# Reordering the opening of a sample in the second phase of a hybrid-decoder kernel

## The diff under test

1. The query is no longer spread by DVE, PE and DVE. POOL stores the queries in DRAM once (`query_dram`); a DMA that reads one row into all 128 partitions of `qb` brings each sample's query: from POOL's queue in the first phase (`load_query`), from SP's in the second (entry `Q` of the new list). DVE waits for it in `new_query`. The load waits until all key slots of the sample before are used.
2. PE's `d_close` is gone in both phases; the last value quad of a sample ends the sum (`stop`), and DVE's `d_close` waits for `v_used`.
3. Second phase, DVE: key slot 0 stands between the query and `d_max_all`, `head_norm` between `d_close` and `d_subtract`; `d_weights` moves behind `forget`.
4. Second phase, PE: `d_sum` moves behind the fourth projection; the wait for `d_lread` moves behind level 0, the one for `d_row` stays, that for `d_end` is gone.
5. Second phase, SP: opening tiles use `ORDER_BQ`, with `turned_x` ahead of position 13.
6. In the first tile of the second phase DVE's waits for POOL's masks stand later.

```diff
-ORDER_OPEN = "K0 V0 V1 K1 K2 K3 K4 V2 V3 K5 K6 V4 V5 K7 V6 V7".split()
 ORDER_B = "K0 V0 V1 V2 V3 K1 K2 K3 K4 K5 K6 V4 V5 K7 V6 V7".split()
+ORDER_BQ = "K0 V0 V1 Q K1 V2 V3 K2 V4 V5 K3 K4 K5 V6 V7 K6 K7".split()
...
 PE value_quad:
-                                   start=False, stop=False, skip_group_check=True)
+                                   start=False, stop=(s == 6 and it % 4 == 3), skip_group_check=True)
...
 PE filler, first phase:
                     if opens:
-                        a_query(g)
-                        if g >= 2:
-                            d_close(g)
                         a_max_spread(g)
...
 PE opening_front:
                 project_half(n, 1, 1, rows)
-                d_query(k)
-                d_close(k)
                 project_half(n, 0, 0, rows)
...
                 value_quad(n + NT, 0, k)
-                d_sum(k)
-                pe.wait_ge(d_lread, k - 3)
                 pe.wait_ge(d_row, k - 3)
-                if k < NS:
-                    pe.wait_ge(d_end, k - 3)
...
 PE b_tile:
                 project(n, (2,))
+                pe.wait_ge(qT_ev, n + 1)
+                if t % 4 == 0:
+                    d_sum(g)
                 pe.wait_ge(g_ev, n + 1)
...
+                    if l == 0 and t % 4 == 0:
+                        pe.wait_ge(d_lread, g - 3)
...
 DVE, first phase:
-            def a_query_out(k):
+            def new_query(k):
+
                 if k >= 2:
                     ve.wait_ge(pst_ready, 4 * (k - 1))
-                ve.wait_ge(pw_full, pw.done(("dq", k)))
-                ve.tensor_copy(qb[:, :], Pw).then_inc(pw_free, 1)
-                ve.wait_ge(pw_free, pw.done(("dq", k)))
+                ve.wait_ge(query_in[k // 4], 16 * (k % 4 + 1))
...
 DVE b_tile:
                 if opening:
-                    d_front(g)
+                    d_max(g)
+                    new_query(g)
+                    key_slot(it, 0, g)
+                    d_max_all(g)
+                    d_close(g)
+                else:
+                    key_slot(it, 0, g)
+                if not first:
+                    head_norm(ycat[:, 0:G], PO[:, :], ssR, t, gwB, rs, yB)
+                if opening:
+                    d_subtract(g)
+                    d_close_out(g)
...
                 if opening:
-                    d_back(g)
+                    d_sum(g)
...
                 forget(P)
+                if opening:
+                    d_weights(g)
...
 POOL:
+            def load_query(k):
+
+                need(pool, k_used, after(32 * k, TWO_FREE) if k else 0)
+                pool.dma_start(qb[:, :], query_dram[16 + k:17 + k, :].partition_broadcast(P).rearrange("p a d -> p (a d)")).then_inc(query_in[0], 16)
...
             for t in range(NT):
+                if t and t % 4 == 0:
+                    load_query(t // 4)
                 value_pages(t, 0)
...
 SP:
+                    if slot == "Q":
+                        k = it // 4
+                        sp.wait_ge(k_used, after(32 * k, TWO_FREE))
...
-                slots(t + NT, ORDER_B, lambda: turned_x(t + 2) if t + 2 <= NT else None, 11)
+                slots(t + NT, ORDER_B if t % 4 else ORDER_BQ, lambda: turned_x(t + 2) if t + 2 <= NT else None, 11 if t % 4 else 13)
```

More of the change, by code:

```diff
@@ L521, in own_row @@
                 return pick[:, TR - 1 - NMETA - b:2 * TR - 1 - NMETA - b]
-            def d_close(k):
-                for j in range(4):
-                    mm = pe.matmul(PD[32 * j:32 * j + HC, :], zero8[0:TR, :], vX[0:TR, :], start=False, stop=True,
-                                   skip_group_check=True)
-                mm.then_inc(d_v1, 1)
             def d_open(k):
@@ L921, in _ @@
             project(n, (2,), TR)
+            pe.wait_ge(qT_ev, n + 1)
+            d_sum(8)
             pe.wait_ge(v_ev, n + 1)
@@ L936, in _ @@
                 if l == 0:
+                    pe.wait_ge(d_lread, 5)
                     pe.wait_ge(ya_load, 16 * NT)
@@ L980, in _ @@
                 value_quad(2 * NT + 3, s, 8)
-            d_close(9)
             pe.wait_ge(d_om, 8)
@@ L1734, in d_weights @@
                 link(ve.tensor_tensor(c, c, sgn[:, :], ALU.mult))
-            def d_front(k):
-                d_query(k)
-                d_max(k)
-                d_query_out(k)
-                d_max_all(k)
-                d_close(k, min(k + 1, NS))
-                d_subtract(k)
-                d_close_out(k)
-            def d_back(k):
-                d_sum(k)
-                d_weights(k)
             def forget(cols):
@@ L1785, in b_tile @@
                     ve.wait_ge(k_st, 32 + 16 * NT)
-                    ve.wait_ge(b_made, 2)
-                    ve.wait_ge(m_made, 43)
-                key_slot(it, 0, g)
-                if not first:
-                    head_norm(ycat[:, 0:G], PO[:, :], ssR, t, gwB, rs, yB)
                 ve.wait_ge(proj, 4 * n + 1)
@@ L1802, in b_tile @@
                 forget(P)
+                if opening:
+                    d_weights(g)
+                if first:
+                    ve.wait_ge(b_made, 2)
+                    ve.wait_ge(m_made, 43)
                 if not opening:
@@ L1858, in _ @@
                     b_tile(4 * (g - 4) + r, g)
-            d_front(8)
             n = NT
+            d_max(8)
+            d_max_all(8)
+            d_close(8)
             head_norm(ycat[:, 0:G], PO[:, :], ssR, NT, gwB, rs, yB)
+            d_subtract(8)
+            d_close_out(8)
             ve.wait_ge(proj, 4 * n + 1)
@@ L1866, in _ @@
             last.then_inc(k_ev, 1)
-            d_back(8)
+            d_sum(8)
             gate(n, gwB[0:TR, :], hgw, TR)
@@ L1875, in _ @@
             forget(TR)
+            d_weights(8)
             ve.wait_ge(kf, NT + 1)
```

45 lines of the change are left out of this document (15 added, 30 removed).

## The program it belongs to

```python
xn = rms_norm(h, norm_w[l])
proj = jnp.einsum('btd,de->bte', xn, w_in[l])
rq, rf, ri, rg, aq, ak, av, ag = jnp.split(proj, ...)
...
# group 1: HGRN2, a gated linear recurrence, chunkwise exact
S_new = exp(b_last) * S + einsum('bhsc,bhsv->bhcv', k * exp(b_last - b), v)
o_rec = rms_norm(o_rec, hgrn_norm_w[l]) * silu(rg)
# group 2: differential attention over the prompt, or over 8192 cached positions per sample
p = softmax(where(mask, q . k * scale, -inf))
a = p[:, :, 0] - lam * p[:, :, 1]
o_att = rms_norm(einsum('bhqk,bkhv->bqhv', a, vf), subln_w[l]) * (1 - lam_init) * silu(ag)
# both
out = jnp.einsum('bte,ed->btd', concatenate([y_rec, y_att]), w_out[l])
return h + out, S_new, k_new, v_new
```

## The kernel as it stood

| | us |
|---|---|
| median of 3 timed runs | 2168.37 |
| the three runs | 2165.95, 2168.37, 5661.98 |
| profiled execution | 2155.72 |
| its span, first to last instruction | 2154.1 |
| PE busy in it | 1960.8 (91%) |
| DVE busy | 1624.2 (75%) |
| ACT busy | 521.7 (24%) |
| POOL busy | 228.1 (11%) |
| mean granted TensorE clock | 0.951 of full |

### Profiler output for the unedited kernel

The page is one execution under the profiler, slowest core; times in us unless marked ns, Lnnn a source line. Parts: engine busy times, 40 slices in busy tenths (PEclk is TensorE's granted clock), DMA queues, the critical chain, the costliest instruction groups (busy, mean ns, idle before and its releaser), DMA issues.

```text
span 2154.1 us, 31882 instructions
## 1 busy us (share of the span) xinstructions
PE 1960.8 (91%) x9722; PEld 1204.2 (56%) x9722; DVE 1624.2 (75%) x3480; ACT 521.7 (24%) x1290; POOL 228.1 (11%) x443
## 2 busy tenths in 40 slices
PE   7899899997988888996779999999989999999887
PEld 4445445543444445553456776677657776677543
DVE  3688768766777787777677886888878886888852
ACT  2233333333433333443301111111111111111110
POOL 1000122111111111111030000000000000000020
PEclk9999999989999999998988999999999999999968
DMA  6354566634444334454255554555535553555563
GB/s 232 113 169 150 163 197 209 199 118 130 161 154 147 108 123 140 149 205 168 91 198 177 177 188 137 189 184 183 182 128 193 190 185 114 186 186 183 174 221 119
DMA packets 165760, 356.56 MB, mean 166 GB/s; under 512 B 21040, under 2 KB 25920, under 8 KB 165600
## 3 DMA queue, kind: packets, MB, share of 16 engines
q1 hardware_dynamic: 131536, 240.41, 34.3%
q0 software_dynamic: 34064, 114.19, 15.9%
HBM read 322.52 MB, written 32.00 MB: 165 GB/s over the span
## 4 chain that ended last, share of the span: by engine, by line
PE 40%; DVE 7%; ACT 2%; SPq 2%; issue 1%; DMA 1%; DVEq 0%; ACTq 0%
PE PS L755 17%; PE PS L839 9%; PE PD L515 3%; PE PS L876 2%; DVE Kt L1379 1%; DVE sc L1384 1%; SPq L2117 1%; DMA Vt<-in_cache_v_dram 1%; PE PS L956 1%; PE PO L896 1%; PE PS L902 1%; PE PO L897 1%; PE PT L770 1%; PE PS L914 1%; PE PT L889 0%
## 5 line engine op out<-in xcount | busy, mean ns | idle before, releaser
L412 PE MATMUL PT<-W,xT 128*128 128x512 f32 x960 | 438.3, 605 | 1.2 <-ACT xT L1016 1.1
L1379 DVE TENSOR_TENSOR Kt<-Kt,qb 128x1024 f32<-128x1024 f32 x256 | 311.9, 1219 | 23.9 <-DMA Kt<-in_cache_k_dram 23.2
L1384 DVE TENSOR_REDUCE sc<-Kt 128x16 f32<-128x1024 f32 x256 | 312.1, 1219 | 8.0
L755 PE MATMUL PS<-W,normw 128*128 128x256 f32 x1024 | 306.6, 381 | 0.0
L412 PEld LDWEIGHTS PT<-W,xT 128*128 128x128 f32 x960 | 179.6, 195 | 196.0 <-issue 193.9
L839 PE MATMUL PS<-region 128*128 128x512 f32 x512 | 236.1, 604 | 3.7 <-ACT region L1244 3.6
L755 PEld LDWEIGHTS PS<-W,normw 128*128 128x128 f32 x1024 | 196.3, 192 | 27.3
L1053 ACT ACTIVATE Pr<-PS,negm 128x512 f32<-128x512 f32 (+7 forms) x192 | 165.1, 863 | 175.6 <-DVE negm L1398 158.4
L481 PE MATMUL PO<-region,PTs 128*128 128x128 f32 x1088 | 149.6, 289 | 26.8 <-issue 25.9
L481 PEld LDWEIGHTS PO<-region,PTs 128*128 128x128 f32 x1088 | 138.8, 202 | 45.5 <-issue 33.3
L457 PE MATMUL PS<-region,Q 64*128 64x512 f32 (+3 forms) x640 | 152.9, 590 | 11.3 <-ACT Pr L1053 11.3
(11 more groups left out here) (384 smaller groups left out, 2435.1 us busy)
## 6 DMA issues: line engine op xcount, KB each, us to landing
Kt<-in_cache_k_dram SPq DMA_DIRECT2D x512, 256.0 KB, 3.0
Vt<-in_cache_v_dram POOLq DMA_DIRECT2D x192, 256.0 KB, 4.0
Vt<-in_cache_v_dram SPq DMA_DIRECT2D x136, 256.0 KB, 3.3
PTs<-in_cache_v_dram SPq DMA_DIRECT2D x64, 256.0 KB, 4.6
W<-in_w_in_dram SPq DMA_DIRECT2D x4, 2048.0 KB, 19.0
xT_scratch<-xT POOLq DMA_DIRECT2D x16, 512.0 KB, 6.3
W<-in_w_in_dram POOLq DMA_DIRECT2D x4, 2048.0 KB, 9.9
Pr<-in_cache_v_dram SPq DMA_DIRECT2D x32, 256.0 KB, 4.7
```

Source lines behind the costliest of these rows:

```text
L412: mm = pe.matmul(Pj, xT[:, c, :], W[:, b, c, :], start=(c == 0), stop=(c == DC - 1))
L755: mm = pe.matmul(PS[:, BANK[b], a], rowsx, W[:, b, c, a], start=(c == 0 and a.start == 0), stop=(c == DC - 1), skip_group_check=True)
L1379: link(ve.tensor_tensor(kp, kp, qb[:, :].unsqueeze(1).to_broadcast([P, 2, G]), ALU.mult))
L1384: ve.tensor_reduce(sc[:, g % 2, bass.ds(r16, 2), :].rearrange("p a c -> p (a c)"), kp.rearrange("p a (c d) -> p (a c) d", d=64), X, ALU.ad ...
```

## A guess before measuring

PE bounds ordinary second-phase tiles; openings lose time as PE and DVE wait for each other, and to late value pages. Terms 7 + 4 + 18.9 + 6.4 + 4.9 = 41.2 us off 2155.7, ratio 0.981, give 2126 us, range 2104 to 2150.

## Measured

Change in run time: -2.4%.

| us | before | after |
|---|---|---|
| median of the timed runs | 2170.06 | 2115.40 |
| profiled span | 2154.1 | 2113.5 |
| PE busy | 1960.8 | 1931.5 |
| DVE busy | 1624.2 | 1610.6 |
| mean granted TensorE clock | 0.951 | 0.960 |

The changed kernel takes 0.9759 of the time of before (95% interval 0.9733 to 0.9785), 2.4% less. A second set of runs of it, beside the last experiments, gave 0.9793 (0.9760 to 0.9825). The forecast was 2126 us, ratio 0.981, with a range of 2104 to 2150.

The account below looks back on a forecast made before the run.

Parts of the forecast that it names:

- Openings, PE's path: Second-phase tiles 4, 8, 12: PE reaches the transposes sooner, key slot 3 comes 6.3 us earlier in each, 18.9 us in all.
- the move of `d_sum`: Second-phase openings: taking `d_sum` with its wait from ahead of the transposes saves 3.55 us of PE's path.
- The clock: Transposes through fourth projection in second-phase openings: full clock instead of 0.77, so 7.83 us instead of 10.10.
- Value pages: Second-phase openings: V4 issued 28 us earlier ends PE's waits for `Vt`; gain 6.4 us, between 0 and 8.6.
- late K3: Rival, second-phase openings: K3 behind V4 lands 3 us later than said, the 6.4 us go; time 2133, chance 0.08.
- slow clock behind the new idle time: Rival: PE's idling of some 2.1 us ahead of level 1 lowers the clock again; time 2137, chance 0.25.
- The larger gain: Rival: full clock from opening to end of levels and all `Vt` waits back; 50 us gained, time 2118, chance 0.12.
- The query: Openings: the broadcast into `qb` lands in 3 to 4 us; second-phase cover 4.5 plus 2.3 us, so it costs nothing.
- the slow row: `final_norm_w`, 512 KB in 19.4 us; rival that the query's broadcast runs like it, time 2195, chance 0.05.
- Tile 0: First tile of the second phase: PE's products, an earlier level start and 1.2 of `Vt` wait give 4 us, between 2 and 6.
- First phase: Four openings: query product, `d_close`, `qb` waits and DVE's copy go; 7 us, between 3 and 9.
- Tail: End of the kernel, no query: `d_sum` behind the projection and one `d_close` less give 4.9 us.

Follow-up runs that it names:

- sum_front: Changed kernel with PE's `d_sum` and DVE's `d_weights` back ahead of the transposes in the four opening tiles; span 2116.1 us, ratio to before 0.9800.
- dve_old: Changed kernel with key slot 0 and `head_norm` on DVE again behind `d_close_out` in the opening tiles; span 2121.7 us, ratio to before 0.9802.
- dve_new_on_before: Kernel before with only DVE's new order of key slot 0 and `head_norm` in second-phase openings; span 2162.1 us, ratio to before 0.9953.
- v_old: Changed kernel with the page order of before in opening tiles, query entry kept; span 2117.7 us, ratio to before 0.9816.
- slot3_early2: Changed kernel with DVE's key slot 3 ahead of `d_weights`, SP's order as in the change; span 2109.6 us, ratio to before 0.9758.
- query_x2: Changed kernel with the second phase's query broadcast done twice, one after the other has landed; span 2115.5 us, ratio to before 0.9754.
- slot3_early: Changed kernel with DVE's key slot 3 ahead of `d_weights` and K3 ahead of V4 in SP's list; span 2129.2 us, ratio to before 0.9804.
- query_x4: Changed kernel with the second phase's query broadcast done four times, each after the last landed; span 2138.4 us, ratio to before 0.9896.

## Review

### Why the prediction was right, point by point

The time lies in the range and the mechanism was the forecast one, PE and DVE waiting for each other in the openings and late value pages. That the sum, 41.2 us, and the difference of the two spans, 40.6, agree so closely is in part luck: the three openings gave 28.8 where the terms had 25.3, the first phase and tile 0 gave 4.3 less than theirs, and the runs themselves differ by 54.7.

- **Openings, PE's path.** The transposes should start 5.95 us earlier and started 6.30 earlier (24.35 us behind the last step of the tile before, against 30.65). Key slot 3 should gain 6.3 and gained 7.0. The new waits of DVE, forecast 2.3 and 2.4, are 2.71 and 2.09; PE's new idle time, forecast 2.1, is 1.85, with full clock behind it. The tiles, forecast 62 to 64, are 62.0, 62.3 and 62.0.
- **The cause inside it was put in the wrong place.** I booked 3.55 us to the move of `d_sum`. sum_front shows that this move is worth 1.3 us a tile, and by DVE's time. The 2.70 of waiting go with DVE's order, worth 3.4 a tile (dve_old), which I had priced at nothing by itself. The sum was right because both moves are in the change.
- **The clock.** I took the 0.77 of the earlier trace rows for a consequence of the wait, and 2.3 us for its price. The stretch fell from 10.10 to 7.98, in which the 0.3 of the sum now lie. dve_new_on_before shows it with that one cause taken away. Two readings beside it were wrong. The stretch was not "the only place of the model tile far from full clock", and it is not so that "waits shorter than 2.70 left no such mark": the 10 us behind PE's waits for `Vt`, of 3.39 in tile 4 and 2.63 in tile 12 of before, have 0.70 and 0.83:

```profile
1372.40:1382.40 10.00, 10.00 (x38) 4.44 (x39) 6.15 (x18) 0.00 (x0) 0.00 (x0) 0.70 0.50 173
1848.87:1858.87 10.00, 10.00 (x49) 5.38 (x50) 7.09 (x18) 0.60 (x1) 0.00 (x0) 0.83 0.48 175
```

- **Value pages.** 6.4 us, with an upper bound of 8.6; the runs give 8.8 and 8.6, at the bound. The differences between the tiles were right (all three come to 68.8 to 69.0 us without the waits, from 73.23, 70.09 and 71.80); each of the three terms was 0.7 to 1.1 short. I had counted DVE's two longer waits. Behind PE's wait for the pages the clock fell, to the 0.70 and 0.83 above in before and to 0.86 over the stretch that ends tile 4 in v_old, and with the new page order alone it is 1.00 there. This probably is the rest; tile 8, which has a term too short as well, had full clock behind its wait, so it isn't all of it. The 2.1 for reading page numbers, for which no row stood, was too small (last section), at no cost, since SP waits there. That K3 would be late next did not come about in after. It did in slot3_early2, where it is wanted 2.5 us sooner.
- **The rivals.** None came about as a whole: no late K3, and no slow clock behind the new idle time in either profile of the changed kernel, though other kernels with the same instructions had it in 3 of 15 tiles (last section). The larger gain came in part, in the value pages.
- **The query.** Landing forecast 3 to 4, measured 4.5; cover forecast 4.5 + 2.3, measured 4.6 + 2.6. It costs nothing, with a margin of 2.6 where I had about 3. The page of the Trainium skill that I cited on this, "DMA: Bandwidth & Descriptors", section "Why a DMA increments its semaphore by 16 and not by 1", splits it over the engines like a page of keys, and by itself it ran like one: 3.0 us, against 3.0 in the earlier trace rows (query_x2). What I left out are the six pages issued right behind it, beside which it took 4.5. Before had a row for that: the value pages issued at this place, into `PTs` and `Pr`, land in 4.6 and 4.7. It is far from the 19.4 of the slow row.
- **Tile 0.** Forecast 4, measured 2.3. The step that failed is the 1.2 for value pages: the wait of 3.84 ahead of that quad went, and PE now waits for DVE's levels instead, which bound this tile. v_old, where PE waits 4.24 for the pages again, has a tile 0 of 83.1 us, no longer than the 84.9 of after. The tile repeats worse than the others: it took 82.6 to 87.7 in the kernels built from the changed one.
- **First phase.** Forecast 7, measured 4.4 in the pair of traces and about 9.7 over all traces. The terms were not wide enough for a clock that differs from run to run. This also explains some 5 of the 14 us by which the medians differ more than the spans (54.7 against 40.6): the profile on which the sum was made had the shortest of four old first phases, by 5 us and more. The other 9 are open.
- **Tail.** Forecast 4.9, measured 5.3.
- **The chances.** "Within 2%" had 0.57 because my forecast lay at that line. The measured 2.4% is inside the range, on the other side of the line.

### What to carry to other kernels

Where two engines pass small results to and fro, look at both before saying which move pays: work that fills the waits of one makes it early at the next hand-over, and the gain appears only when that hand-over, and the transfers behind it, are moved as well. DVE's move alone gained 0.5%, the whole change 2.4%. A short wait of TensorE may cost twice, once as the wait and once as the clock behind it, but the same wait does not always bring the second cost. And the profile on which a sum is built is one draw: stretches that repeat (the 55.56 us tiles) can be summed to 0.1 us, those that don't need several traces.

### What the runs showed of the hardware

- Reading 16 page numbers into SP's registers takes 4.5 to 5.7 us of the queue (v_old, slot3_early), not the 2.1 that I had counted; in v_old two loads of 1.56 and 1.46 us are more than half of it. It is free only where SP waits anyway.
- Behind an idle time of 2.70 us of TensorE the next 10 us (transposes and fourth projection) had a mean granted clock of 0.73 to 0.82 in six openings of six; every other opening (36, in 12 profiles) has 1.00 in the same stretch. But the length of the wait doesn't decide by itself. Ahead of level 1 the same instructions wait 1.85 to 2.19 us in 21 tiles, and the clock behind is 1.00 in 18 and 0.83 in three (tile 8 of v_old and of query_x4, tile 12 of query_x2). And behind waits of 3.32 (before, tile 8) and 3.26 (slot3_early, tile 12) it is 1.00.
- A broadcast of one DRAM row of 2 KB to 128 partitions landed in 3.0 to 3.3 us with nothing issued behind it, like a page of keys (3.0), and in 4.5 (median) with six pages right behind it.
